# One ring of sixteen row buffers for two expert tables, and one value row in eight summed on VectorE, in a one-core decoder step

## The chip, the cores and the metric

The kernel runs on one core of one Trainium2 chip. The metric is device time in microseconds, as the median over executions. TensorE (PE) multiplies, VectorE (DVE) and ScalarE (ACT) work element by element, GpSimd (POOL) issues the indirect DMAs that gather table rows, and SyncE (SP) issues the plain DMAs.

## The reference, cut to what matters

Two layers of a decoder run on 512 prompt tokens and 64 sample tokens. Layer 0 mixes tokens by latent attention (with 4096 cached keys for each of 8 sample sequences), layer 1 by windowed attention. Behind each comes the expert mixer, which picks for every token 8 x 16 = 128 of 16384 experts, each one row of `u_tab` and one of `v_tab`:

```python
def peer(h, w_q, sub_keys, u_tab, v_tab):
    ...
    best_s, best_pos = lax.top_k(cand_s, PEER_TOPK)
    experts = jnp.take_along_axis(cand_i, best_pos, axis=-1)
    gates = jax.nn.softmax(best_s, axis=-1).astype(h.dtype)
    ...
        u = u_tab[e_b]
        act = jax.nn.gelu(jnp.einsum('td,thkd->thk', x_b, u), approximate=False)
        return jnp.einsum('thk,thkd->td', g_b * act, v_tab[e_b])
```

A row has 1024 float32 numbers, 4 KB. For 128 tokens at a time, "slot" k is the k-th expert of every token: one gather of 128 rows from U, and one from V. Per layer there are 4 prompt tiles of 128 slots and a sample tile of 64 slots (its two halves of partitions take different experts), so 576 slots, 1152 gathers of 524 KB, 604 MB.

## The kernel before

The stages run one after the other: modulation rows, latent attention of the prompt, then `peer` for layer 0, windowed attention, `peer` for layer 1, the final norm. `peer` first computes the queries and picks experts (`peer_keys`), then calls `peer_rows`, which is what the change touches and where most of the time is spent.

`peer_rows` writes out by hand a list of instructions for each engine, indexed by a position `now` from 0 to 588. The engines run their lists side by side and meet only at semaphores.

- **POOL** (L1551) issues the gathers in groups of RG = 8 slots, in the order U0, U1, V0, U2, V1, U3, V2, ... (group numbers). It has a ring of six buffers for U and one of six for V (`ur`, `vr`, `RING = 6`); a gather into slot s first waits until slot s-6 of the same table has been used.
- **DVE** at position `now` multiplies the U rows of slot `now` by the tokens and sums them (`dot`, L1581), which frees the U buffer. Behind the second dot of a group come the coefficients of the group before it (`coefs`, L1591). Between dots it also picks and numbers the experts of the next tile (`rank`, L1252 to L1260; `key_numbers`, L1608 to L1610), and at a tile's end scales and adds its sum (`add`, L1644).
- **ACT** makes the GELU of a group (L1772) and, for slot `now - 10`, a diagonal matrix of its coefficients (L1780), in eight buffers.
- **PE** for slot `now - 12` multiplies this diagonal by the V rows and accumulates in two PSUM banks (`mix`, L1876 and L1877), which frees the V buffer.

In layer 0 the latent attention of the 64 sample tokens over the cache is woven into the same lists (`latent_step`): 72 parts of up to 512 keys, four steps each, spread over positions 0 to 383. PE transposes keys (L1888, L1889), makes scores (L1897 to L1899), transposes probabilities (L1916) and sums values (L1908); DVE takes maxima (L1662) and copies partial sums (L1672); ACT copies and takes exponents; SP loads the cache pages (37.7 MB in all). From position ST = 384 on, the sample tokens' output projection, norm and expert choice follow (`sample_step`); SP loads for it three rows of modulation (L1528), the matrix `w_uv` (L1531) and `w_o`. Each list runs in order, so an engine that waits holds back all that stands behind.

```python
                    for slot in range(g * RG, (g + 1) * RG):
                        if slot >= RU:
                            pool.wait_ge(S_uf, slot - RU + 1)
                        rows(u_tab, ur[slot % RU], slot, u_in[slot % RU])
                if g >= 1:
                    for slot in range((g - 1) * RG, g * RG):
                        if slot >= RV:
                            pool.wait_ge(S_vf, slot - RV + 1)
                        rows(v_tab, vr[slot % RV], slot, v_in[slot % RV])
```

## Time and profile before

| | |
|---|---|
| median of 3 runs (lowest, highest) | 5549.97 us (5547.41, 5565.53) |
| the profiled execution, its span | 5556.81 us, 5554.6 us |
| TensorE clock granted, mean | 0.829 |
| PE, DVE, ACT, POOL busy | 3896.2, 2569.7, 974.8, 2643.8 us |
| layer 0, first gather to last gather | 850.3 to 2847.5 us |
| layer 1, first gather to last gather | 3630.1 to 5522.8 us |
| rows moved by the gathers | 1208 MB of 1381 MB |

The two stretches of gathers make 3890 of the 5555 us. Within them 16 gathers (8 of U, 8 of V) take 24 to 29 us. PE shows as busy for 70% of the span, but matmuls overlap in its pipeline and their ends are modelled, so this is not PE at its peak. The clock is the mean of what the throttle granted, as a share of 2.4 GHz.

### The profile page before, as it was taken

To read this page: it belongs to the slowest core of one execution; us is meant where nothing else is said; L and a number is where in the kernel's file an instruction comes from. 1 tells how busy PE (TensorE), PEld (TensorE's weight loads), DVE (VectorE), ACT (ScalarE), POOL (GpSimd) and SP (SyncE) were. 2 spreads that over 40 slices of the span, in tenths; PEclk is the share of its full clock that TensorE was granted. 3 is DMA by queue.
4 is the path that set the end of the run, shared out by engine and by line. 5 is a ranking of instruction groups with operands and counts; after the bars stand their busy time and mean duration, and the time that the engine had idled before them with its cause. 6 is when DMAs were issued, how large, how long until landed. Compare 5 with 4: busy or idle time off the path is not lost. (4 is left out here: it accounts for less than half of the span.)

```text
span 5554.6 us, 41706 instructions
## 1 busy us (share of the span) xinstructions
PE 3896.2 (70%) x11081; PEld 1879.6 (34%) x11081; DVE 2569.7 (46%) x6419; ACT 974.8 (18%) x2603; POOL 2643.8 (48%) x2407
## 2 busy tenths in 40 slices
PE   2477787888888888676658877846656665666565
PEld 0244443444444444243214543512222222222221
DVE  1125285555554554456422632854444444444433
ACT  0122112333333332111010311100100110100101
POOL 0000005666666666667730000066666666666775
PEclk7799898999999999888878558967877787787788
DMA  9300118998989889999970011178988898898898
GB/s 350 119 6 0 55 56 305 316 337 321 326 313 334 310 314 330 350 349 328 340 270 4 0 51 46 47 264 312 323 317 308 319 330 306 322 325 310 309 340 288
DMA packets 509377, 1381.48 MB, mean 249 GB/s; under 512 B 84466, under 2 KB 176691, under 8 KB 508276
## 3 DMA queue, kind: packets, MB, share of 16 engines
q0 software_dynamic: 331776, 1208.11, 60.5%
q1 hardware_dynamic: 176996, 170.89, 9.6%
q8 instruction: 75, 1.23, 0.1%
q14 instruction: 98, 0.80, 0.0%
q10 hardware_dynamic: 432, 0.44, 0.0%
HBM read 1374.86 MB, written 6.09 MB: 249 GB/s over the span
## 5 line engine op out<-in xcount | busy, mean ns | idle before, releaser
L1876 PE MATMUL bank<-px_v,px_d 128*128 128x512 f32 (+1 forms) x2304 | 1354.0, 673 | 1130.3 <-DMA px_v<-in_peer_v,px_experts 1044.6
L1581 DVE SCALAR_TENSOR_TENSOR px_u<-px_u,h 128x1024 f32<-128x1024 f32 x1152 | 1379.8, 1223 | 1420.1 <-DMA px_u<-in_peer_u,px_experts 1409.1
L1551 POOL DMA_INDIRECT px_u<-in_peer_u,px_experts x1152 | 1271.3, 1104 | 1016.5 <-DVE px_experts L1625 400.1
L1551 POOL DMA_INDIRECT px_v<-in_peer_v,px_experts x1152 | 1320.7, 1146 | 682.4 <-PE bank L1877 417.8
L1877 PE MATMUL bank<-px_v,px_d 128*128 128x512 f32 (+1 forms) x2304 | 1286.5, 642 | 0.0
L1876 PEld LDWEIGHTS bank<-px_v,px_d 128*128 128x128 f32 (+1 forms) x2304 | 442.2, 206 | 1707.5 <-issue 1148.8
L1877 PEld LDWEIGHTS bank<-px_v,px_d 128*128 128x128 f32 (+1 forms) x2304 | 468.9, 204 | 660.2 <-issue 660.2
L1780 ACT ACTIVATE px_d<-ident,px_coef 128x128 f32<-128x128 f32 x1024 | 344.2, 391 | 1401.4 <-DVE px_coef L1591 1384.6
L1386 PE MATMUL bank<-pk_hT,pk_w 128*128 128x512 f32 x512 | 228.4, 600 | 0.0
L1662 DVE TENSOR_REDUCE px_ntop<-bank 128x1 f32<-128x512 f32 (+1 forms) x72 | 46.0, 639 | 387.0 <-PE bank L1899 386.4
L1386 PEld LDWEIGHTS bank<-pk_hT,pk_w 128*128 128x128 f32 x512 | 96.3, 193 | 109.6 <-issue 109.6
L1772 ACT ACTIVATE px_gelus<-px_dots 128x8 f32<-128x8 f32 x144 | 30.0, 208 | 582.0 <-DVE px_u L1581 581.5
L1908 PE MATMUL bank<-px_room 128*128 128x256 f32 x512 | 123.3, 384 | 0.0
L270 PE MATMUL bank<-mr_w,cT 128*9 128x512 f32 x384 | 53.6, 721 | 98.9 <-DMA mr_w<-in_w_mod 98.9
L1013 POOL COPY wt_qs<-qkv 128x1024 f32 x4 | 4.2, 1041 | 241.2 <-POOLq L1056 143.1
L1908 PEld LDWEIGHTS bank<-px_room 128*128 128x128 f32 x512 | 99.7, 195 | 44.0 <-issue 33.5
L993 PE MATMUL bank<-sp_w,sp_hT 128*128 128x512 f32 x240 | 106.5, 604 | 5.9 <-DVE qkv L960 5.1
L1888 PE MATMUL bank<-ident,px_room 128*128 128x128 f32 x512 | 92.6, 283 | 24.3 <-DMA px_room<-in_cache_mla_kpe 24.3
L1304 POOL TENSOR_TENSOR pk_rms_inv<-pk_squares,stat 128x4 f32<-128x4 f32 (+1 forms) x2 | 0.4, 198 | 217.7 <-ACT junk L1315 217.7
L1897 PE MATMUL bank<-px_room,qlT 128*128 128x512 f32 x128 | 77.7, 692 | 26.4 <-ACT px_room L1794 26.4
L1809 ACT COPY px_room<-bank 128x512 f32<-128x512 f32 (+1 forms) x72 | 39.6, 549 | 313.3 <-PE bank L1916 277.8
L1581 DVE DVE_READ_ACCUMULATOR px_u<-px_u,h 128x1 f32 x1152 | 94.0, 82 | 0.0
(350 smaller groups left out, 3899.5 us busy)
## 6 DMA issues: line engine op xcount, KB each, us to landing
mr_w<-in_w_mod SPq DMA_DIRECT2D x24, 2048.0 KB, 20.1
px_room<-in_cache_mla_ckv SPq DMA_DIRECT2D x256, 128.0 KB, 4.1
px_u<-in_peer_u,px_experts POOLq DMA_INDIRECT x1152, 6.3
px_v<-in_peer_v,px_experts POOLq DMA_INDIRECT x1152, 6.1
pk_w<-in_peer_w_q SPq DMA_DIRECT2D x32, 512.0 KB, 3.7
px_room<-in_peer_w_q SPq DMA_DIRECT2D x16, 512.0 KB, 8.4
mod_prompt<-mod_rows SPq DMA_DIRECT2D x4, 1536.0 KB, 6.1
sp_w<-in_swa_w_qkv SPq DMA_DIRECT2D x1, 6144.0 KB, 19.0
```

The source lines that it names most:

```text
L270: last = pe.matmul(bank[STRIPS * (r % 2) + j][strip(j), :], cT[:, c, :], w[r % 2][j][:, c, :], start=(c == 0), stop=(c == DC - 1))
L993: last = pe.matmul(bank[2 + n][:], hT[:, c, :], w[:, c, n * 512:(n + 1) * 512], start=(c == 0), stop=(c == DC - 1))
L1386: last = pe.matmul(wide[:], w[p][:, c, :], hT[:, c, 0:SEQ], start=(c == 0), stop=(c == DC - 1))
L1551: pool.indirect_dma_start(ring[:], None, table, offset(ap=experts[:, slot:slot + 1], axis=0)).then_inc(landed, 16)
L1581: nc.vector.scalar_tensor_tensor(out=u[:], in0=u[:], scalar=1.0, in1=h2[:, tile_of(slot), :], op0=ALU.mult, op1=ALU.mult, accum_out=dots[: ...
L1662: kd.step(nc.vector.tensor_reduce(ntop[:, b % 2, g:g + 1], src, AX_X, ALU.max, negate=True))
L1780: nc.scalar.activation(diag[slot % RD][:, 0:shape.shape[1]], shape[:], ACT.Copy, scale=coef[:, slot % KEEP:slot % KEEP + 1]).then_inc(S_d, 1)
L1876: pe.matmul(bank[0][0:m, :], d[:, 0:m], v[:, 0:512], start=first, stop=last)
L1877: pe.matmul(bank[1][0:m, :], d[:, 0:m], v[:, 512:D], start=first, stop=last).then_inc(S_vf, 1)
L1888: pe.transpose(bank[2 + c][:, j * P:(j + 1) * P], page[:, j, c * P:(c + 1) * P], ident[:])
L1897: pe.matmul(out, qlT[:, 0, b, :], k0, start=True, stop=False)
L1908: last = pe.matmul(bank[7][:, 0:KL], probsT[:, j * P:(j + 1) * P], page[:, j, 0:KL], start=(j == 0), stop=(j == GP - 1))
```

## The change

One ring of 16 buffers takes the place of the two of six. A gather has a place n in the queue (`u_th`, `v_th`), uses buffer n mod 16, and waits until the gather n-16 has been used. Since POOL's order stays (U group, V group, ...), U groups from the second on fall on buffers 8 to 15 and V groups but the last on buffers 0 to 7. In layer 0, for slots under 384, slot 3 of each group of eight is no longer mixed on PE: DVE multiplies its V rows by the coefficients and adds them to `junk` (`weigh`, at position slot + 13), and `add` adds this to PE's sum. ACT and PE leave these 48 slots out. To make room, `cT` is freed after the modulation rows, `num` lies on `ijf`, and `ms` lies on `qlT`, so its load and the two before it wait until the attention over the cache is done.

```diff
-RING = 6
+RING = 16
...
-    DIAG_AT, MIX_AT = 10, 12
+    DIAG_AT, SUM_AT, MIX_AT = 10, 13, 12
...
-    ur = [sbuf(s, tag + f"u{i}", [P, D]) for i in range(RU)]
-    vr = [sbuf(s, tag + f"v{i}", [P, D]) for i in range(RV)]
+    row_buf = [sbuf(s, tag + f"rows{i}", [P, D]) for i in range(RING)]
...
+    u_th = lambda slot: slot if slot < RG else slot // RG * 2 * RG - RG + slot % RG
+    v_th = lambda slot: (slot // RG + 1) * 2 * RG + slot % RG if slot < ALL - RG else slot + ALL
...
+    summed = lambda slot: latent is not None and slot < ST and slot % RG == 3
...
-        ms = sbuf(s, tag + "ms", [P, D])
+        ms = qlT[:, 0].rearrange("p b n -> p (b n)")
...
             sp.wait_ge(S_ex, NTP)
-            for dst, ls, at in ((gate0_s, 0, 2 * D), (shift_s, 1, 0), (ms[:], 1, D)):
+            sp.wait_ge(S_pps, PARTS)
+            for dst, ls, at in ((gate0_s, 0, 2 * D), (shift_s, 1, 0), (ms, 1, D)):
...
-            sp.wait_ge(S_pps, PARTS)
             sp.dma_start(wuv, a["mla_w_uv"][0].rearrange("(c p) h n -> p c (h n)", p=P)).then_inc(S_wuv, 16)
...
+            def gather(table, slot, n):
+                if n >= RING:
+                    freed, slots = released(n - RING)
+                    pool.wait_ge(freed, slots)
+                pool.indirect_dma_start(row_buf[n % RING][:], None, table, offset(ap=experts[:, slot:slot + 1], axis=0)).then_inc(landed[n % RING], 16)
...
+            def weigh(slot):
+                n = v_th(slot)
+                v, scale = row_buf[n % RING], coef[:, slot % KEEP:slot % KEEP + 1]
+                dve.wait_ge(landed[n % RING], landings(n))
+                dve.wait_ge(S_c, slot // RG + 1)
+                if summed_to[slot]:
+                    dve.wait_ge(S_vs, summed_to[slot])
+                if slot % HK < RG:
+                    if slot >= HK:
+                        dve.wait_ge(S_out, 3 * (slot // HK))
+                    nc.vector.tensor_scalar(junk[:], v[:], scale, None, ALU.mult).then_inc(S_vs, 1)
+                else:
+                    nc.vector.scalar_tensor_tensor(out=junk[:], in0=v[:], scalar=scale, in1=junk[:], op0=ALU.mult, op1=ALU.add).then_inc(S_vs, 1)
...
+                if summed(HK * t + 3):
+                    dve.wait_ge(S_vs, summed_to[HK * (t + 1)])
+                    for n in range(2):
+                        nc.vector.tensor_tensor(junk[:, n * 512:(n + 1) * 512], bank[n][:], junk[:, n * 512:(n + 1) * 512],
+                                                ALU.add).then_inc(S_both, 1)
+                    dve.wait_ge(S_both, 2 * t + 2)
+                    nc.vector.tensor_tensor(junk[:], junk[:], g, ALU.mult).then_inc(S_out, 2)
...
+                if now >= SUM_AT and now - SUM_AT < ALL and summed(now - SUM_AT):
+                    weigh(now - SUM_AT)
...
-                    diagonal(now - DIAG_AT)
+                    if not summed(now - DIAG_AT):
+                        diagonal(now - DIAG_AT)
...
-                    mix(now - MIX_AT)
+                    if not summed(now - MIX_AT):
+                        mix(now - MIX_AT)
```

POOL's queue in layer 0, gathers 12 to 21 of the layer, before. `px0_u` and `px0_v` are the two rings; `px0_u_free` and `px0_v_free` count used rows.

```order
L1551 DMA px0_u2<-in_peer_u,px0_experts 128x1024 [waits px0_u_free]
L1551 DMA px0_u3<-in_peer_u,px0_experts 128x1024 [waits px0_u_free]
L1551 DMA px0_v0<-in_peer_v,px0_experts 128x1024
L1551 DMA px0_v1<-in_peer_v,px0_experts 128x1024
L1551 DMA px0_v2<-in_peer_v,px0_experts 128x1024
L1551 DMA px0_v3<-in_peer_v,px0_experts 128x1024
L1551 DMA px0_v4<-in_peer_v,px0_experts 128x1024
L1551 DMA px0_v5<-in_peer_v,px0_experts 128x1024
L1551 DMA px0_v0<-in_peer_v,px0_experts 128x1024 [waits px0_v_free]
L1551 DMA px0_v1<-in_peer_v,px0_experts 128x1024 [waits px0_v_free]
```

The same queue with the change, gathers 30 to 39 (the end of U group 2 and V group 1). `px0_v_summed` counts the rows that DVE has summed.

```order
L1558 DMA px0_rows14<-in_peer_u,px0_experts 128x1024 [waits px0_u_free]
L1558 DMA px0_rows15<-in_peer_u,px0_experts 128x1024 [waits px0_u_free]
L1558 DMA px0_rows0<-in_peer_v,px0_experts 128x1024 [waits px0_v_free]
L1558 DMA px0_rows1<-in_peer_v,px0_experts 128x1024 [waits px0_v_free]
L1558 DMA px0_rows2<-in_peer_v,px0_experts 128x1024 [waits px0_v_free]
L1558 DMA px0_rows3<-in_peer_v,px0_experts 128x1024 [waits px0_v_summed]
L1558 DMA px0_rows4<-in_peer_v,px0_experts 128x1024 [waits px0_v_free]
L1558 DMA px0_rows5<-in_peer_v,px0_experts 128x1024 [waits px0_v_free]
L1558 DMA px0_rows6<-in_peer_v,px0_experts 128x1024 [waits px0_v_free]
L1558 DMA px0_rows7<-in_peer_v,px0_experts 128x1024 [waits px0_v_free]
```

The order of the gathers is the same. What moved is the buffer: the seventh and eighth of a group took the buffer of the first and second of that same group, and now every gather takes that of its own place one group of its table earlier; the fourth of V waits for DVE.

PE's list in layer 0 between two steps of the latent attention, before (`v_in` and, with the change, `rows_in` are the landings by buffer; the `px_room` rows are steps of the latent attention).

```order
L1876 MATMUL bank<-px_v,px_d 128x512 [waits v_in0,px0_diag_ready]
L1877 MATMUL bank<-px_v,px_d 128x512
L1916 MATMUL bank<-ident,px_room 128x128 [waits px0_probs_ready]
L1916 MATMUL bank<-ident,px_room 128x128 x3
L1876 MATMUL bank<-px_v,px_d 128x512 [waits v_in1,px0_diag_ready]
L1877 MATMUL bank<-px_v,px_d 128x512
L1888 MATMUL bank<-ident,px_room 128x128 [waits px0_kv_in2]
```

The same place with the change.

```order
L1915 MATMUL bank<-px_rows,px_d 128x512 [waits rows_in2,px0_diag_ready]
L1916 MATMUL bank<-px_rows,px_d 128x512
L1955 MATMUL bank<-ident,px_room 128x128 [waits px0_probs_ready]
L1955 MATMUL bank<-ident,px_room 128x128 x3
L1927 MATMUL bank<-ident,px_room 128x128 [waits px0_kv_in2]
```

The pair of matmuls for the fourth slot of the group is gone from between the transposes of probabilities and the transposes of keys. Of DVE's list nothing is taken, and one instruction in each group is added.

## Rows read from the trace of the kernel before

**Rows 1.** Windows: four busy pairs per engine, clock, DMA share, GB/s; latent attention first.
```profile
900.00:2200.00 1300.00, 1112.70 (x3349) 554.70 (x3347) 673.97 (x1381) 419.40 (x903) 821.32 (x728) 0.93 0.91 323
2230.00:2600.00 370.00, 273.42 (x800) 134.98 (x800) 206.59 (x496) 51.22 (x178) 249.37 (x219) 0.87 0.96 339
2640.00:2850.00 210.00, 141.52 (x293) 45.77 (x292) 82.88 (x148) 21.03 (x80) 146.18 (x137) 0.85 0.94 341
3680.00:5270.00 1590.00, 973.71 (x1915) 411.63 (x1916) 733.32 (x1427) 170.65 (x552) 1081.17 (x958) 0.79 0.89 315
5300.00:5500.00 200.00, 126.33 (x256) 41.91 (x256) 84.32 (x153) 18.30 (x72) 144.54 (x131) 0.83 0.94 341
```
**Rows 2.** Windows again: a slice behind position 384, one in the sample tile.
```profile
2363.00:2502.00 139.00, 104.58 (x394) 59.06 (x393) 82.30 (x246) 21.10 (x82) 91.02 (x79) 0.88 0.99 348
2641.00:2780.00 139.00, 87.80 (x179) 29.05 (x177) 62.52 (x110) 13.67 (x54) 99.39 (x93) 0.83 0.95 343
```
**Rows 3.** Groups by line, POOL, 3680 to 5270 us: count, busy us, mean ns, idle before.
```profile
L1551 POOL DMA_INDIRECT px_v<-in_peer_v,px_experts x480 | 556.3, 1159 | 250.3 <-PE bank L1877 136.6 <-issue 113.6
L1551 POOL DMA_INDIRECT px_u<-in_peer_u,px_experts x478 | 525.0, 1098 | 261.9 <-DVE px_u L1581 134.5 <-issue 127.3
```
**Rows 4.** Timeline of POOL, one group of layer 1: start, duration, instruction, idle before.
```profile
4199.45 0.94 POOL L1551 DMA_INDIRECT px_u<-in_peer_u,px_experts  x1 [0.30 <-issue]
...
4205.66 0.94 POOL L1551 DMA_INDIRECT px_u<-in_peer_u,px_experts  x1 [0.30 <-issue]
4207.20 0.94 POOL L1551 DMA_INDIRECT px_u<-in_peer_u,px_experts  x1 [0.59 <-DVE px_u L1581]
4211.59 1.75 POOL L1551 DMA_INDIRECT px_u<-in_peer_u,px_experts  x1 [3.46 <-DVE px_u L1581]
4213.65 0.94 POOL L1551 DMA_INDIRECT px_v<-in_peer_v,px_experts  x1 [0.30 <-issue]
4214.89 1.98 POOL L1551 DMA_INDIRECT px_v<-in_peer_v,px_experts  x1 [0.30 <-issue]
...
4225.45 0.94 POOL L1551 DMA_INDIRECT px_v<-in_peer_v,px_experts  x1 [1.32 <-PE bank L1877]
4226.69 0.94 POOL L1551 DMA_INDIRECT px_u<-in_peer_u,px_experts  x1 [0.30 <-issue]
```
**Rows 5.** Timeline of DVE there: the dot of the row issued at 4199.45.
```profile
4205.63 1.29 DVE L1581 SCALAR_TENSOR_TENSOR px_u<-px_u,h 128x1024 f32<-128x1024 f32 x1 [15.19 <-DMA px_u<-in_peer_u,px_experts]
```
**Rows 6.** Groups by line, POOL, 900 to 2200 us (latent attention).
```profile
L1551 POOL DMA_INDIRECT px_v<-in_peer_v,px_experts x366 | 420.9, 1150 | 236.3 <-PE bank L1877 152.1 <-issue 84.2
L1551 POOL DMA_INDIRECT px_u<-in_peer_u,px_experts x362 | 400.8, 1107 | 240.7 <-DVE px_u L1581 147.6 <-issue 93.1
```
**Rows 7.** Waits of POOL, 5300 to 5500 us: total, times, longest.
```profile
POOL px_v L1551 <- PE bank L1877: 20.1, 16, 2.2
```
**Rows 8.** Groups by line, PE, 900 to 2200 us.
```profile
L1876 PE MATMUL bank<-px_v,px_d 128*128 128x512 f32 x726 | 409.1, 647 | 162.5 <-DMA px_v<-in_peer_v,px_experts 154.5 <-ACT px_d L1780 8.0
L1877 PE MATMUL bank<-px_v,px_d 128*128 128x512 f32 x727 | 396.4, 628 | 0.0
```
**Rows 9.** SP's load of `w_uv`, and by tile `px_room`: its first matmuls, landings.
```profile
2200.91 0.40 SPq L1531 DMA_DIRECT2D px_room<-in_mla_w_uv  x1
L1934 PE MATMUL bank<-px_room x64: 222/222/270, 2214.8 to 2218.5; 128*64 128x64 f32 x64
px_room<-in_mla_w_uv SPq DMA_DIRECT2D x1, 1024.0 KB, 8.9
```
**Rows 10.** Waits of DVE, 900 to 2200 us: total, times, longest.
```profile
DVE px_ntop L1662 <- PE bank L1899: 380.0, 48, 15.7
```
**Rows 11.** Groups by line, DVE, 3680 to 5270 us.
```profile
L1581 DVE SCALAR_TENSOR_TENSOR px_u<-px_u,h 128x1024 f32<-128x1024 f32 x479 | 571.3, 1224 | 848.9 <-DMA px_u<-in_peer_u,px_experts 845.1
```

More of the change, by code:

```diff
@@ L9 @@
+import itertools
 from contextlib import ExitStack, contextmanager
@@ L143, in tiles @@
             body(NTP, 1)
-        landed = [[nc.alloc_semaphore(name=f"{table}_in{i}") for i in range(RING)] for table in "uv"]
+        landed = [nc.alloc_semaphore(name=f"rows_in{i}") for i in range(RING)]
         scratch = nc.dram_tensor("swa_scratch", (DB, DS, H, HD), F32).ap()
         mod_rows = nc.dram_tensor("mod_rows", (DB + 1, 4, 3 * D), F32).ap()
-        setup(nc, a, sbuf, sem, bank, x, ident, cT, stat)
-        modulation_rows(nc, a, sbuf, sem, bank, cT, mod_rows)
+        with nc.sbuf_tensor("cT", [P, DC, DB + 1], F32) as cT:
+            setup(nc, a, sbuf, sem, bank, x, ident, cT, stat)
+            modulation_rows(nc, a, sbuf, sem, bank, cT, mod_rows)
         kept = ExitStack()
@@ L1417, in peer_rows @@
     RG = 8
[L1418 removed]
+    RD = 8
     KEEP = 4 * RG
@@ L1437, in peer_rows @@
     pair = sbuf(s, tag + "pair", [P, NS])
-    num = sbuf(s, tag + "num", [P, 2, HK])
+    num = ijf
     hot = mod[0][:, 0:2 * D].rearrange("p (k i) -> p k i", i=TOPK)
     bvt, bpt = ranks["all_best"], ranks["all_places"]
-    u_in, v_in = landed
-    landings = lambda slot, ring: 16 * (layer * (ALL // ring) + slot // ring + 1)
-    names = "u_free v_free gelu coef diag_ready out_step experts_ready rank_step const_in shifted exp_ready gate_step"
-    (S_uf, S_vf, S_g, S_c, S_d, S_out, S_ex, S_rank, S_in, S_sub, S_exp, S_gate) = [sem(tag + n) for n in names.split()]
+    u_th = lambda slot: slot if slot < RG else slot // RG * 2 * RG - RG + slot % RG
+    v_th = lambda slot: (slot // RG + 1) * 2 * RG + slot % RG if slot < ALL - RG else slot + ALL
+    landings = lambda n: 16 * (layer * (2 * ALL // RING) + n // RING + 1)
+    names = "u_free v_free v_summed gelu coef diag_ready out_step experts_ready rank_step const_in shifted exp_ready gate_step both"
+    (S_uf, S_vf, S_vs, S_g, S_c, S_d, S_out, S_ex, S_rank, S_in, S_sub, S_exp, S_gate, S_both) = [sem(tag + n) for n in names.split()]
     u_tab, v_tab = a["peer_u"].rearrange("l e d -> (l e) d"), a["peer_v"].rearrange("l e d -> (l e) d")
@@ L1450, in peer_rows @@
     tile_of = lambda slot: min(slot // HK, NTP)
+    summed = lambda slot: latent is not None and slot < ST and slot % RG == 3
+    summed_to = [0, *itertools.accumulate(int(summed(slot)) for slot in range(ALL))]
+    mixed_to = [slot - n for slot, n in enumerate(summed_to)]
     gate_s = mod[1][:, 2 * D:3 * D] if latent is None else None
@@ L1549, in _, with released @@
         def _(pool):
-            def rows(table, ring, slot, landed):
-                pool.indirect_dma_start(ring[:], None, table, offset(ap=experts[:, slot:slot + 1], axis=0)).then_inc(landed, 16)
+            def gather(table, slot, n):
[3 more added lines that the diff above has]
+                pool.indirect_dma_start(row_buf[n % RING][:], None, table, offset(ap=experts[:, slot:slot + 1], axis=0)).then_inc(landed[n % RING], 16)
+            def released(n):
+                if n in u_slot:
+                    return S_uf, u_slot[n] + 1
+                slot = v_slot[n]
+                return (S_vs, summed_to[slot + 1]) if summed(slot) else (S_vf, mixed_to[slot + 1])
+            u_slot = {u_th(slot): slot for slot in range(ALL)}
+            v_slot = {v_th(slot): slot for slot in range(ALL)}
             for g in range(GROUPS + 1):
@@ L1562, in _ @@
                     for slot in range(g * RG, (g + 1) * RG):
-                        if slot >= RU:
-                            pool.wait_ge(S_uf, slot - RU + 1)
-                        rows(u_tab, ur[slot % RU], slot, u_in[slot % RU])
+                        gather(u_tab, slot, u_th(slot))
                 if g >= 1:
                     for slot in range((g - 1) * RG, g * RG):
-                        if slot >= RV:
-                            pool.wait_ge(S_vf, slot - RV + 1)
-                        rows(v_tab, vr[slot % RV], slot, v_in[slot % RV])
+                        gather(v_tab, slot, v_th(slot))
         @block.vector
@@ L1639, in add @@
             def add(t, g, rows):
[L1640 removed]
+                dve.wait_ge(S_vf, mixed_to[min(HK * (t + 1), ALL)])
                 if t:
                     dve.wait_ge(S_out, 3 * t)
[L1643 to L1645 removed]
+                if summed(HK * t + 3):
[5 more added lines that the diff above has]
+                    nc.vector.tensor_tensor(junk[:], junk[:], g, ALU.mult).then_inc(S_out, 2)
+                else:
+                    for n in range(2):
+                        nc.vector.tensor_tensor(junk[0:rows, n * 512:(n + 1) * 512], bank[n][0:rows, :],
+                                                g[0:rows, n * 512:(n + 1) * 512], ALU.mult).then_inc(S_out, 1)
                 dve.wait_ge(S_out, 3 * t + 2)
@@ L1777, in diagonal @@
                     act.wait_ge(S_c, slot // RG + 1)
-                if slot >= RD:
-                    act.wait_ge(S_vf, slot - RD + 1)
-                nc.scalar.activation(diag[slot % RD][:, 0:shape.shape[1]], shape[:], ACT.Copy,
+                n = mixed_to[slot]
+                if n >= RD:
+                    act.wait_ge(S_vf, n - RD + 1)
+                nc.scalar.activation(diag[n % RD][:, 0:shape.shape[1]], shape[:], ACT.Copy,
                                      scale=coef[:, slot % KEEP:slot % KEEP + 1]).then_inc(S_d, 1)
```

22 lines of the change are left out of this document (9 added, 13 removed).

## The prediction

> **What bounds the kernel now.** I read the page first (busy time: no engine is near its span), then windows over the two stretches in which expert rows are gathered, since these hold 3890 of 5555 us. There the 16 DMA engines have the largest share: 0.91 in the latent attention of layer 0, 0.96 behind it, 0.89 in the prompt tiles of layer 1, and 0.94 in both sample tiles [rows 1]. The reader is to see that the DMA is nearly full and not full, and that the rate rises and falls with the share (315 GB/s at 0.89, 348 at 0.99 [rows 1, 2]).
>
> Next I ask who holds the missing tenth. POOL issues all gathers, in one order. In layer 1's stretch it has 958 of them in 1590 us, so 16, one group of U and one of V, take 1590 / 958 x 16 = 26.6 us [rows 1]. POOL's time in this is 1081.3 us of issue, 1.13 us each; 240.9 us of short gaps that wait for nothing, 0.30 us each; and 271.1 us of waits for a buffer, half on DVE's dots and half on PE's mixing [rows 3, 4]. That sums to the stretch: POOL never rests but for buffers. The waits come to 271.1 / 958 x 16 = 4.5 us a group. Without them 16 gathers cost POOL 16 x (1.13 + 0.30) = 22.9 us.
>
> The timeline shows where they sit. Six U gathers go out 1.24 us apart; the seventh waits for the dot of the first of the same group, the eighth for that of the second, behind an expert pick on DVE (3.46 us); then seven V gathers, and the eighth waits for PE [rows 4]. A row issued at 4199.45 is taken up by DVE at 4205.63 [rows 4, 5]: 6.2 us under way. A ring of six is used up before the first row is back and multiplied. The same holds in the latent attention, harder: 299.7 us of waits on 728 gathers, 6.6 us a group [rows 6], of 28.6.
>
> **The change part by part.**
>
> *Sixteen buffers.* A gather now waits for the one of its own place a whole group of its table earlier, which is 16 places up the queue, issued over 20 us before; its row lands after 6.2 us and is used 1.3 us later, or, for a V row, once the row lands, since its diagonal was made before. So both kinds of wait go, and what is late next is the DMA: if POOL took 22.9 us a group, the DMA would have to move in it what takes 0.89 x 26.6 = 23.6 us of its time [rows 1]. DMA binds, by a little, and POOL stands just below. No stretch sits at 1.00; the fullest is at 0.99 and the sample tiles, where POOL still waits on PE (20.1 us in 200 [rows 7]), at 0.94 and 0.95 [rows 1, 2]. I take 0.97 for layer 1, between them, since POOL has only 3% to spare to fill a gap with. Bounds: 0.94 and 1.00.
>   - Layer 1, prompt tiles, 3630 to 5300: 1670 x (1 - 0.89 / 0.97) = 138 us (bounds 89 and 184).
>   - Layer 1, sample tile, 5300 to 5523: 223 x (1 - 0.94 / 0.97) = 7 us (0 and 13).
>   - Layer 0, sample tile, 2640 to 2847: the same, 6 us (0 and 12).
>   - Layer 0, latent attention, 850 to 2204: here the DMA also carries the cache, already in its 0.91. I take 0.965, a touch lower, as the engines here go in step: 1354 x (1 - 0.91 / 0.965) = 77 us (43 and 122).
>   - Between, 2204 to 2640: to 0.975, 436 x (1 - 0.96 / 0.975) = 7 us (0 and 17).
>
>   Sum 235 us, bounds 132 and 348.
>
> *One V row in eight on DVE.* It takes 48 slots off PE. A slot's mixing is (409.1 + 396.4) / 363 = 2.2 us of PE [rows 8], so 107 us of work, 100 of it in the 45 slots of the window. PE in this window is busy 1112.7 of 1300 us and waits 154.5 for V rows to land [rows 1, 8], which leaves 3% idle for other reasons. At my new length of 1300 x 0.91 / 0.965 = 1226 us, PE without this part would be busy 91% and with it (1112.7 - 100) / 1226 = 83%. I price it at nothing by itself; it is the room that lets the 77 us above happen. If the DMA did not bind it would be worth up to its 107 us. DVE gains 48 operations on two 128x1024 inputs, 1.3 us each as a dot [rows 5], 62 us; DVE is at 674 of 1300 [rows 1], so they lie in its idle time. Behind each stand, on DVE, the next dots and the score maxima on which PE waits later; 1.3 us once in 28 is covered by rings of eight. POOL's wait at the fourth V gather is for a row summed after the dot of a U row issued 11 gathers before, at least 15 us, against 6.2 + 1.3 + 1.3 us. That is free, and with DVE's own lateness of some us still so.
>
> *Tile ends.* `add` gets one more pass, so PE's next tile starts some 1.2 us later, three times: 4 us at most, hidden by the ring; I take 0.
>
> *Loads moved.* Six loads of 256 KB now stand in front of `w_uv` on SP's queue. It was issued at 2200.9, took 8.9 us to land and was wanted at 2214.8 [rows 9]: 5 us of room. 1.5 MB at the 339 GB/s of that stretch are 4.6 us if they have the DMA to themselves, 9 if they share it evenly with gathers, and the six issues take time as well. I put it at 3 us on PE, bounds 0 and 12.
>
> *Freed `cT`, shared `num`.* Addresses alone: nothing.
>
> Net: 235 - 3 = 232 us. The profiled execution took 5556.8 us (span 5554.6), so 5325; the median of the runs is 5550.0, 7 lower, so 5318. I say 5320 us, 4.1% less.
>
> **A rule that speaks against.** An issue takes 0.94 us, and 1.75 or 1.98 when it falls beside DVE's dots [rows 4]; the mean is 1.13 in both stretches [rows 3, 6]. The sum takes this mean as it is. The Trainium skill, GPSIMD Engine Reference, section Specifications, gives the reason: the engine's SBUF interfaces are shared with VectorE and contend with its instructions on two SBUF inputs; dots and the added sums are such. By that rule a faster cycle puts the same dots into less time and slows each issue, which is the second rival.
>
> **The rivals.**
> - *Only part of the gain (0.22).* Something in step binds before the DMA does, most likely in the latent attention, where DVE already waits 380.0 us for PE's scores [rows 10]; or the share stays at the sample tiles' 0.94. With that everywhere the gain is 132 us: 5418. For: no stretch of pure gathers exceeds 0.95 [rows 2]. Against: POOL waits on PE there.
> - *POOL slowed by DVE (slower, 0.04).* Place: each issue beside a dot. If the mean issue went from 1.13 to 1.42 us, a group would cost POOL 16 x 1.72 = 27.5 us, 0.9 over today's 26.6, over 144 groups 130 us: 5680. It decides from a mean of 1.36 us (16 x 1.66 = 26.6). For: 1.98 us exists. Against: with dots on DVE for 571.3 of 1590 us, 36%, the mean is 1.13 [rows 3, 11], and the change raises that share by a tenth of itself.
> - *No change (0.04).* The idle tenth belongs to the DMA engines themselves, which get uneven work, and POOL's waits only mirror it: 5550. Or the ring does not act as one: U and V keep eight fixed buffers each, and were eight no better than six, the time would stay. Against: 0.99 was held for 139 us, though there one byte in seven is of plain loads (79 gathers of 0.524 MB are 41 of 48 MB), and 0.95 with gathers alone [rows 2].
> - *POOL binds, at full share (0.12).* The DMA takes all that POOL issues, 8.4 MB in 22.9 us or 366 GB/s. Then layer 1 gains its upper bound and layer 0 nearly: 5230. The Trainium skill, DMA: Bandwidth & Descriptors, section Bandwidth, gives two limits: about 358 GB/s for HBM per core, and 425 measured with one core alone. By the first, 8.4 MB take 23.4 us and this rival falls; by the second it stands.
>
> **How the numbers follow.** Forecast as worked out: 0.58; the others as above. The range takes the forecast's own spread (5265 to 5375, shares of 0.955 to 0.985) and reaches to the partial gain and near the full one: 5245 to 5425. A measurement of this kernel can tell a difference over about 0.3%, 17 us. Faster by more: 0.58 + 0.22 + 0.12 = 0.92; within: 0.04; slower: 0.04.
>
> **What would show it.** Right: POOL's waits on L1581 and L1877 of today nearly gone in layer 1's windows, the mean issue below 1.2 us, a DMA share of 0.96 or more and some 345 GB/s, 16 gathers in 24.0 to 24.6 us; in the latent attention 27 us, PE busy about 83%, its waits for V rows still there. Wrong: waits that stay with sixteen buffers, or a mean issue of 1.3 us and a share still under 0.92. Then the ring was not what held POOL.

## The result, and the profile after

The changed kernel takes 5055.1 us (median of 4 runs, 5049.0 to 5057.0) beside 5555.5 us before (4 runs): a ratio of 0.910, 95% interval 0.908 to 0.912. I had forecast 5320 us in a range of 5245 to 5425, so the sign was right and the gain, 500 us, over twice the 232 that I had summed. The profiled execution took 5054.5 us, its span 5052.7, which is 501.9 us less than before. By stage, from the start of the first and last gather of each layer in the timeline:

| stretch | before | after | difference | forecast |
|---|---|---|---|---|
| up to the first gather | 850.3 | 848.5 | -1.8 | 0 |
| layer 0, first to last gather | 1997.2 | 1751.4 | -245.8 | -87 |
| between the layers | 782.6 | 791.9 | +9.3 | 0 |
| layer 1, first to last gather | 1892.7 | 1621.6 | -271.1 | -145 |
| after the last gather | 31.8 | 39.3 | +7.5 | 0 |

The same timelines give the time of 16 gathers (one U group and one V group), counting the 1152 gathers of a layer in queue order:

| stretch, in groups of 16 gathers | before | after | difference in all | forecast |
|---|---|---|---|---|
| layer 0, latent attention (48) | 28.5 | 24.3 | -202 | -77 |
| layer 0, behind it up to slot 511 (16) | 27.1 | 26.2 | -15 | -4 |
| layer 0, sample tile (8) | 24.5 | 20.9 | -29 | -6 |
| layer 1, prompt tiles (64) | 26.5 | 22.7 | -239 | -138 |
| layer 1, sample tile (8) | 24.8 | 20.8 | -33 | -7 |

The two stretches behind the last gathers grew by 9.3 and 7.5 us: with sixteen buffers the gathers run further ahead of the work on their rows. With two rings of six (the second experiment) they are 783 and 32 us, as before the change.

The page of the kernel after, the total busy times and the 40 slices of DMA:

```profile
span 5052.7 us, 41329 instructions
...
PE 3784.7 (75%) x10889; PEld 1836.4 (36%) x10889; DVE 2634.7 (52%) x6470; ACT 962.0 (19%) x2555; POOL 2635.0 (52%) x2407
...
DMA  9400024999999999999981001229999999999998
GB/s 345 169 6 0 34 67 138 389 385 386 393 343 385 380 355 366 384 375 318 396 305 46 5 15 57 60 73 360 346 398 349 356 393 367 353 392 373 353 401 322
```

Windows over the kernel after, columns as in [rows 1]: latent attention, behind it, layer 0's sample tile, layer 1's prompt tiles, its sample tile.

```profile
900.00:2100.00 1200.00, 1062.92 (x3372) 538.18 (x3371) 769.56 (x1488) 416.50 (x892) 904.42 (x777) 0.95 1.01 375
2100.00:2420.00 320.00, 240.24 (x713) 125.23 (x713) 200.38 (x487) 48.16 (x170) 228.31 (x205) 0.86 0.98 359
2450.00:2590.00 140.00, 107.27 (x211) 32.67 (x210) 72.44 (x131) 16.04 (x63) 107.70 (x107) 0.84 1.01 396
3450.00:4830.00 1380.00, 982.47 (x1946) 414.76 (x1944) 746.99 (x1441) 173.17 (x559) 1083.92 (x972) 0.84 0.98 369
4850.00:5000.00 150.00, 111.81 (x226) 35.18 (x224) 76.34 (x138) 15.81 (x63) 115.25 (x115) 0.88 1.02 403
```

The shares stand at 0.98 to 1.02, as if the DMA were full everywhere; yet at shares that close together it moves 359 to 403 GB/s. (The stages of layer 0 also carry smaller loads, so they compare less well than those of layer 1, 369 and 403.) A share is the time that the packets took, summed and divided by the span of 16 engines. It can exceed 1, and it need not be work.

POOL's groups by line say who was. First layer 1, 3450 to 4830 us (columns as in [rows 3]):

```profile
L1558 POOL DMA_INDIRECT px_rows<-in_peer_v,px_experts x484 | 583.5, 1206 | 147.6 <-issue 138.4 <-PE bank L1916 9.1
L1558 POOL DMA_INDIRECT px_rows<-in_peer_u,px_experts x488 | 501.3, 1027 | 148.8 <-issue 148.8
```

The same groups in the latent attention, 900 to 2040 us:

```profile
L1558 POOL DMA_INDIRECT px_rows<-in_peer_v,px_experts x373 | 449.4, 1205 | 130.5 <-issue 101.3 <-PE bank L1916 15.3 <-DVE junk L1607 10.4
L1558 POOL DMA_INDIRECT px_rows<-in_peer_u,px_experts x376 | 423.7, 1127 | 134.4 <-issue 111.0 <-DVE px_rows L1592 23.4
```

In layer 1 the 271.1 us of waits of [rows 3] are 9.1. What is left is issue: 972 gathers of (583.5 + 501.3) / 972 = 1.116 us, gaps of (138.4 + 148.8) / 972 = 0.295 us, and 0.009 us of waits; 16 times their sum is 22.7 us, the whole cycle. POOL hardly waits for a buffer any more, so its own pace is the bound.

A view that the forecast did not use shows what the DMA did: the median time from issue to landing, in layer 1 from 3700 to 4800 us. Before, then after:

```profile
px_v<-in_peer_v,px_experts POOLq DMA_INDIRECT x328, 6.0
```

```profile
px_rows<-in_peer_v,px_experts POOLq DMA_INDIRECT x390, 6.3
```

At 315 and at 370 GB/s a row is under way equally long. Had the DMA been the bound at 370, I would expect gathers to queue and land later, as they do in a kernel below.

In the latent attention the waits went from 299.7 us in 1300 [rows 6] to 49.1 in 1140, 10.4 of them for the rows that DVE sums. In the timeline of the kernel after the issues of a group follow each other at 1.24 us, each behind the 0.30 us gap, with no wait at the seventh:

```profile
4112.04 0.94 POOL L1558 DMA_INDIRECT px_rows<-in_peer_v,px_experts  x1 [0.30 <-issue]
4113.28 0.93 POOL L1558 DMA_INDIRECT px_rows<-in_peer_v,px_experts  x1 [0.30 <-issue]
4114.52 0.94 POOL L1558 DMA_INDIRECT px_rows<-in_peer_u,px_experts  x1 [0.30 <-issue]
```

PE in the latent attention, the waits of the kernel after (total, times, longest; 900 to 2040 us):

```profile
PE bank L1915 <- DMA px_rows<-in_peer_v,px_experts: 68.7, 27, 8.4
PE bank L1936 <- ACT px_room L1832: 26.0, 10, 8.1
PE bank L1973 <- DMA px_room<-in_mla_w_uv: 19.8, 1, 19.8
```

The waits for V rows went from 154.5 us [rows 8] to 68.7, and PE is at 1062.92 of 1200 us, 89%. The last line is the moved load: PE waits 19.8 us for it.

### The profile page after: what moved, and what is told of

The parts are those of the page before. It is cut to its first block and busy times, and to the rows that moved or that the text cites. A ratio compares the mean times of both kernels' runs of the same rounds, so it can differ in the third digit from the quotient of the medians.

```text
span 5052.7 us, 41329 instructions
## 1 busy us (share of the span) xinstructions
PE 3784.7 (75%) x10889; PEld 1836.4 (36%) x10889; DVE 2634.7 (52%) x6470; ACT 962.0 (19%) x2555; POOL 2635.0 (52%) x2407
## 5 line engine op out<-in xcount | busy, mean ns | idle before, releaser
L1592 DVE SCALAR_TENSOR_TENSOR px_rows<-px_rows,h 128x1024 f32<-128x1024 f32 x1152 | 1380.4, 1225 | 1002.1 <-DMA px_rows<-in_peer_u,px_experts 988.7
L1915 PE MATMUL bank<-px_rows,px_d 128*128 128x512 f32 (+1 forms) x2208 | 1283.1, 666 | 678.6 <-DMA px_rows<-in_peer_v,px_experts 629.8
L1558 POOL DMA_INDIRECT px_rows<-in_peer_u,px_experts x1152 | 1231.1, 1069 | 774.4 <-DVE px_experts L1652 401.1
L1558 POOL DMA_INDIRECT px_rows<-in_peer_v,px_experts x1152 | 1352.4, 1174 | 417.3 <-issue 317.7
L1916 PE MATMUL bank<-px_rows,px_d 128*128 128x512 f32 (+1 forms) x2208 | 1221.8, 637 | 0.0
L1915 PEld LDWEIGHTS bank<-px_rows,px_d 128*128 128x128 f32 (+1 forms) x2208 | 420.7, 204 | 1233.1 <-issue 1056.2
L1916 PEld LDWEIGHTS bank<-px_rows,px_d 128*128 128x128 f32 (+1 forms) x2208 | 444.5, 201 | 627.2 <-issue 627.2
L1818 ACT ACTIVATE px_d<-ident,px_coef 128x128 f32<-128x128 f32 x976 | 329.4, 391 | 1166.6 <-DVE px_coef L1618 1132.1
L1927 PE MATMUL bank<-ident,px_room 128*128 128x128 f32 x512 | 89.9, 278 | 24.3 <-DMA px_room<-in_cache_mla_kpe 24.3
```

The lines of the kernel that those rows point to most:

```text
L1558: pool.indirect_dma_start(row_buf[n % RING][:], None, table, offset(ap=experts[:, slot:slot + 1], axis=0)).then_inc(landed[n % RING], 16)
L1592: nc.vector.scalar_tensor_tensor(out=u[:], in0=u[:], scalar=1.0, in1=h2[:, tile_of(slot), :], op0=ALU.mult, op1=ALU.mult, accum_out=dots[: ...
L1818: nc.scalar.activation(diag[n % RD][:, 0:shape.shape[1]], shape[:], ACT.Copy, scale=coef[:, slot % KEEP:slot % KEEP + 1]).then_inc(S_d, 1)
L1915: pe.matmul(bank[0][0:m, :], d[:, 0:m], v[:, 0:512], start=first, stop=last)
L1916: pe.matmul(bank[1][0:m, :], d[:, 0:m], v[:, 512:D], start=first, stop=last).then_inc(S_vf, 1)
L1927: pe.transpose(bank[2 + c][:, j * P:(j + 1) * P], page[:, j, c * P:(c + 1) * P], ident[:])
```

## The experiments

After the result my theory was: the ring gives layer 1's gain and a part of layer 0's; the sum on DVE is needed for the rest, since PE would bind in the latent attention without it; and POOL's own pace is now the limit. The first three runs take the change apart.

**The ring alone.**

```diff
-    summed = lambda slot: latent is not None and slot < ST and slot % RG == 3
+    summed = lambda slot: False
```

> The changed kernel with all V rows mixed on PE again; the ring of sixteen stays. POOL-bound theory (now both layers run at POOL's own pace, 16 x (issue + 0.30)): layer 1 as in the changed kernel, 22.7 us for 16 gathers, since nothing of it differs there. In the latent attention PE would be busy (1062.9 + 95) / 1200 = 97% at the changed kernel's pace, so PE takes over as the bound and 16 gathers take 25.5 to 26 us instead of 24.4: 5100 to 5130 us. Rival (the ring did it all, the sum on DVE buys nothing): 5050 to 5060.

Measured: 5041.1 us (5036.9 to 5049.4), ratio 0.908 [0.906, 0.909]. That is 14 us under the changed kernel, with intervals that overlap: the sum gains nothing. The latent attention takes 24.2 us a group, where I had expected 25.5 to 26. One window of it shows how PE bears this. The kernel after:

```profile
900.00:2040.00 1140.00, 1011.04 (x3238) 514.97 (x3237) 742.94 (x1446) 406.22 (x862) 871.49 (x749) 0.95 1.01 375
```

The ring alone, that window, and then its group of mixing matmuls on PE by line:

```profile
900.00:2040.00 1140.00, 1080.67 (x3465) 549.39 (x3464) 693.91 (x1410) 424.54 (x917) 867.35 (x754) 0.98 1.01 377
```

```profile
L1915 PE MATMUL bank<-px_rows,px_d 128*128 128x512 f32 x744 | 393.1, 610 | 28.0 <-DMA px_rows<-in_peer_v,px_experts 27.9
```

PE carries 95% instead of 89%, and its waits for V rows shrink from 68.7 to 27.9 us. Its granted clock is 0.98 instead of 0.95 of 2.4 GHz (0.93 before [rows 1]), and a mixing matmul takes 610 ns, where it took 647 before [rows 8]. PE's work fitted. My theory's part about PE fell.

**The sum alone**, two rings of six as before, everything else of the change kept (the moved loads too).

```diff
-RING = 16
+RING = 12
...
+    R = RING // 2
+    u_at = lambda slot: slot % R
+    v_at = lambda slot: R + slot % R
```

> Two rings of six as before, but one V row in eight of layer 0 summed on DVE. Theory: layer 1 as before, 26.6 us for 16 gathers; in the latent attention the wait for the sixth-last V row shortens a little as PE is relieved: 5500 to 5540 us. Rival (PE was what held the latent attention): layer 0 gains near what it gained in the whole change, 245 us: about 5310.

Measured: 5603.8 us (5594.7 to 5609.5), ratio 1.009 [1.007, 1.011]: 0.9% slower, where I had expected a small gain. Layer 1 is as before (26.5 us a group); layer 0 takes 2044.9 us, 48 more: 29.3 us a group in the latent attention, 27.6 behind it. POOL's waits in the latent attention, 900 to 2040 us, are all still there:

```profile
L1559 POOL DMA_INDIRECT px_rows<-in_peer_v,px_experts x308 | 353.2, 1147 | 217.6 <-PE bank L1913 147.5 <-issue 70.1
L1559 POOL DMA_INDIRECT px_rows<-in_peer_u,px_experts x311 | 343.0, 1103 | 228.5 <-DVE px_rows L1590 149.2 <-issue 79.3
```

PE fell to 910 of 1140 us, and it gave nothing: less work on PE did not make POOL's buffers come free sooner. 39 of the 48 us lie in the first 48 groups, before PE's wait for the moved loads reaches POOL; its waits for buffers grew there from 6.5 to 7.4 us a group. So most of it comes from buffers that are freed later, and at most 9 us from the loads.

**Two rings of seven**, with the sum; the same edit as the last with `RING = 14`.

> Two rings of seven, with the sum on DVE. If only POOL's waits count: the seventh gather of a group waits for nothing new, the eighth for the dot of the first, which was issued 8.7 us earlier and needs 6.2 + 1.3 us, more behind an expert pick (3.4 us); one wait of 1 to 3 us stays in a group: 23.5 to 24.5 us in layer 1, 5130 to 5220 us in all. Rival (how many gathers are under way sets the DMA rate, step by step): half of the gain is left out, about 5300.

Measured: 5134.8 us (5123.5 to 5153.3), ratio 0.925 [0.923, 0.928]; 23.2 us a group in layer 1 (23.5 to 24.5 expected), 24.9 in the latent attention. One more buffer for each table brings 84% of what sixteen shared ones bring (421 of 500 us). The waits of 134.5 and 136.6 us [rows 3] were for rows issued within the same burst of eight; the seventh goes out six issues, some 7.4 us, behind the first, the eighth seven, and with seven buffers only the eighth needs a row of its own burst, a little later than that row lands and is used. POOL in layer 1, 3700 to 4800 us:

```profile
L1559 POOL DMA_INDIRECT px_rows<-in_peer_v,px_experts x378 | 450.2, 1191 | 133.1 <-issue 103.4 <-PE bank L1913 29.7
L1559 POOL DMA_INDIRECT px_rows<-in_peer_u,px_experts x383 | 401.3, 1048 | 116.8 <-issue 116.8
```

**Half the bytes.** This asks whether the DMA binds at a share of 0.98. Each gather fetches rows of 512 numbers (of other table rows, so this kernel computes something else); the second half of each buffer is set to zero once in front of each layer's lists. The number of gathers and all work on PE and DVE stay.

```diff
-    u_tab, v_tab = a["peer_u"].rearrange("l e d -> (l e) d"), a["peer_v"].rearrange("l e d -> (l e) d")
+    u_tab, v_tab = a["peer_u"].rearrange("l e (h d) -> (l e h) d", h=2), a["peer_v"].rearrange("l e (h d) -> (l e h) d", h=2)
...
-                pool.indirect_dma_start(row_buf[n % RING][:], None, table, offset(ap=experts[:, slot:slot + 1], axis=0)).then_inc(landed[n % RING], 16)
+                pool.indirect_dma_start(row_buf[n % RING][:, 0:512], None, table, offset(ap=experts[:, slot:slot + 1], axis=0)).then_inc(landed[n % RING], 16)
```

> The changed kernel, each gather fetches rows of 512 numbers (from another place of the table) into the first half of the buffer, the second half is zero: half the bytes, the same number of issues. Theory that POOL binds: layer 1 stays at 22 to 22.7 us for 16 gathers, and the time within 2% of 5055. Rival (the DMA binds, only at a higher rate than I took): 16 gathers fall to what PE and DVE allow, 17 to 19 us, and the time to 4600 to 4800.

Measured: 5077.3 us in a single run, no faster than the kernel after; about 9 us of it pass before the first gather, where the buffers are set to zero. Windows over 3700 to 4800 us, layer 1's prompt tiles. The kernel before, then the kernel after:

```profile
3700.00:4800.00 1100.00, 670.21 (x1321) 283.07 (x1319) 514.75 (x1007) 118.38 (x381) 742.20 (x659) 0.79 0.88 315
```

```profile
3700.00:4800.00 1100.00, 784.24 (x1547) 331.21 (x1548) 592.43 (x1141) 136.79 (x443) 863.38 (x777) 0.84 0.98 370
```

Half the bytes:

```profile
3700.00:4800.00 1100.00, 759.35 (x1504) 321.32 (x1504) 581.70 (x1125) 133.66 (x432) 869.84 (x756) 0.83 0.64 180
```

And its landing times in this window:

```profile
px_rows<-in_peer_v,px_experts POOLq DMA_INDIRECT x379, 3.7
```

756 gathers against 777. With half the bytes rows land in 3.7 us instead of 6.3, and POOL issues no faster (its mean issue is even longer, 1.152 us against 1.111; why is open), so the DMA had not held it. And the share of 0.98 became 0.64, not 0.49: a gather engages the DMA engines for a time that half the bytes do not halve. Only one stretch gained clearly, slots 384 to 511 of layer 0: 24.3 us a group against 26.2.

**Half the dots.** Every dot runs over 512 of its 1024 numbers; half of the product is left out, in both layers.

```diff
-                nc.vector.scalar_tensor_tensor(out=u[:], in0=u[:], scalar=1.0, in1=h2[:, tile_of(slot), :], op0=ALU.mult, op1=ALU.mult,
+                nc.vector.scalar_tensor_tensor(out=u[:, 0:512], in0=u[:, 0:512], scalar=1.0, in1=h2[:, tile_of(slot), 0:512], op0=ALU.mult, op1=ALU.mult,
```

> The changed kernel with dots over the first 512 of 1024 numbers of each U row, which leaves half of that product out. Theory (an issue on POOL runs slow beside a DVE instruction with two SBUF inputs): the mean issue in layer 1 falls from 1.11 to 1.03 us or less and 16 gathers from 22.7 to 21.0 to 21.5 us, the time to 4900 to 4970. Rival (the slow issues have another cause, such as descriptors that wait for the DMA): the mean issue stays at 1.10 or more and the time at 5055, since DVE is not the bound.

Measured: 4883.5 us in a single run. The same window, and POOL's groups in it:

```profile
3700.00:4800.00 1100.00, 863.75 (x1704) 355.53 (x1703) 420.01 (x1228) 148.32 (x486) 841.15 (x850) 0.86 1.02 405
```

```profile
L1558 POOL DMA_INDIRECT px_rows<-in_peer_v,px_experts x424 | 427.5, 1008 | 129.2 <-issue 112.2 <-PE bank L1916 16.8 <-DVE px_rows L1592 0.3
L1558 POOL DMA_INDIRECT px_rows<-in_peer_u,px_experts x426 | 413.9, 972 | 129.9 <-issue 125.0 <-DVE px_rows L1592 4.9
```

The mean issue fell from 1.111 to 0.990 us, 16 gathers from 22.7 to 20.7 us, more than I had expected. DVE's dots stretch POOL's issues. Here the dots are shorter as well; the next kernel keeps their length.

**Tokens in PSUM.** In layer 1 the token tile is copied once per tile to PSUM (two tiles of 1024 numbers, on banks 2 to 5), and each dot reads one input from SBUF and one from PSUM.

```diff
+                tokens = h2[:, tile_of(slot), :]
+                if layer == 1:
+                    t, tokens = tile_of(slot), bank[8 + tile_of(slot) % 2][:]
+                    if slot % HK == 0:
+                        if t >= 2:
+                            dve.wait_ge(S_uf, HK * (t - 1))
+                        nc.vector.tensor_copy(tokens, h2[:, t, :]).then_inc(S_tok, 1)
+                        dve.wait_ge(S_tok, t + 1)
...
-                nc.vector.scalar_tensor_tensor(out=u[:], in0=u[:], scalar=1.0, in1=h2[:, tile_of(slot), :], op0=ALU.mult, op1=ALU.mult,
+                nc.vector.scalar_tensor_tensor(out=u[:], in0=u[:], scalar=1.0, in1=tokens, op0=ALU.mult, op1=ALU.mult,
```

> The changed kernel, but in layer 1 the token tile that the dots read lies in PSUM (one copy per tile), so a dot has one SBUF input instead of two and lasts as long. Theory: issues in layer 1 stay near 0.94 us beside dots, and 16 gathers fall from 22.7 to the DMA's pace of the sample tile, 21.0 us: 4940 to 4970 us in all. Rival (dots slow POOL whatever they read, or the DMA was already the bound at 22.7): 5045 to 5060.

Measured: 4918.9 us (4911.1 to 4927.5), ratio 0.885 [0.882, 0.887], 136 us under the kernel after and below the 4940 that I had expected at best. Five views of it: the dots' group (3450 to 4700 us), the window of layer 1, POOL's groups and a landing time in that window, and from the timeline one issue that runs beside a dot:

```profile
L1604 DVE SCALAR_TENSOR_TENSOR px_rows<-px_rows,wide 128x1024 f32<-128x1024 f32 x487 | 576.4, 1217 | 503.2 <-DMA px_rows<-in_peer_u,px_experts 497.0
```

```profile
3700.00:4800.00 1100.00, 857.15 (x1709) 355.43 (x1708) 644.08 (x1241) 151.18 (x493) 815.76 (x855) 0.88 1.02 407
```

```profile
L1562 POOL DMA_INDIRECT px_rows<-in_peer_v,px_experts x430 | 411.6, 957 | 141.3 <-issue 105.3 <-PE bank L1928 36.0
L1562 POOL DMA_INDIRECT px_rows<-in_peer_u,px_experts x425 | 404.3, 951 | 143.0 <-issue 106.5 <-DVE px_rows L1604 36.6
```

```profile
px_rows<-in_peer_v,px_experts POOLq DMA_INDIRECT x430, 11.2
```

```profile
4202.74 1.21 DVE L1604 SCALAR_TENSOR_TENSOR px_rows<-px_rows,wide 128x1024 f32<-128x1024 f32 x1
4203.14 0.94 POOL L1562 DMA_INDIRECT px_rows<-in_peer_u,px_experts  x1 [0.31 <-DVE px_rows L1604]
```

A dot is as long as before (1.217 us, [rows 11]: 1.224), yet an issue beside it takes 0.94 us where it could take 1.75 or 1.98 [rows 4]. One pair of lines is an example; the timelines of this window give the count. In the kernel before, 212 issues began while a dot ran and overlapped it by more than 0.1 us, and 127 of them took over 1.2 us; in the kernel after, 129 of 301. With the tokens in PSUM it is none of 393, and the longest takes 0.95. So what stretched them was the second SBUF input, not DVE's being busy. The rule that the prediction took from the Trainium skill, GPSIMD Engine Reference, section Specifications, agrees with this. Why some issues beside a dot were stretched and others not is not shown.

Waits for buffers come back, 72.6 us in 1100, and here rows land late: 11.2 us against 6.3. This is what a queue in the DMA would look like. The 40 slices of this kernel's page say the same; in layer 1 none exceeds 409 GB/s:

```profile
GB/s 345 184 6 0 34 56 71 385 384 380 392 366 359 396 374 353 357 383 358 360 392 188 5 0 30 65 58 161 409 404 409 409 403 409 398 409 409 403 409 317
```

**The same under six buffers.** The tokens' edit on the kernel before.

> The kernel before, with its two rings of six, and only the tokens of layer 1 in PSUM. Theory (POOL's issues and its waits for buffers made the cycle, not the DMA's 0.89): issues fall from 1.13 to 0.95 us, of which the waits give back a part, so 16 gathers of layer 1 fall from 26.6 to 23.7 to 25 us, the time to 5440 to 5500. Rival (the latency of a row and its use set the cycle whatever an issue costs): layer 1 stays at 26 us or more, 5520 or more.

Measured: 5477.3 us in a single run. POOL, 3700 to 4800 us:

```profile
L1555 POOL DMA_INDIRECT px_v<-in_peer_v,px_experts x348 | 334.4, 961 | 246.0 <-PE bank L1889 165.2 <-issue 80.8
L1555 POOL DMA_INDIRECT px_u<-in_peer_u,px_experts x345 | 329.2, 954 | 191.9 <-DVE px_u L1593 101.6 <-issue 90.3
```

693 gathers in 1100 us are 25.4 us a group: issues of 0.957, gaps of 0.247, together 19.3, and waits of 266.8 / 693 x 16 = 6.2. Issues that are 2.8 us a group cheaper gain only 1.2, since waits of 4.5 became 6.2. Here the ring holds most of it back, and the pace of issue hides in part behind it.

**Something small on POOL.** Two runs put one instruction in front of every gather of layer 1 in the kernel after. First a memset of one column:

```diff
+                if layer == 1:
+                    nc.gpsimd.memset(tick[:, n:n + 1], 0.0)
```

> The changed kernel with one small memset on POOL (0.10 us in the profile of the changed kernel, and a gap) in front of each of the 1152 gathers of layer 1. Theory that POOL's own pace is the bound: each costs its full 0.15 to 0.4 us, 16 gathers of layer 1 go from 22.7 to 25 to 29 us, the time up by 170 to 460 us; layer 0 unchanged. Rival (POOL keeps pace with something else, its gaps are slack): the time stays within 1% of 5055.

Measured: 5052.5 us in a single run, no difference. The group shows why this run told nothing: 0.118 us each, and the gap in front of a gather shrank from 0.30 to 0.19 us, so the memset ran inside it (3700 to 4800 us):

```profile
L1561 POOL DMA_INDIRECT px_rows<-in_peer_v,px_experts x385 | 467.1, 1213 | 73.6 <-issue 73.6
...
L1560 POOL MEMSET px_tick<- 128x1 f32 x773 | 91.0, 118 | 0.3
```

So an add, which is longer:

```diff
+                if layer == 1:
+                    nc.gpsimd.tensor_tensor(tick[:, n:n + 1], stat[:, 3:4], stat[:, 3:4], ALU.add)
```

> As the run with the memset, but the extra operation is an add of 0.20 us instead of 0.12 us; the memset fitted exactly into the 0.30 us gap ahead of an issue (0.12 + 0.19). Theory (POOL's pace is the bound of layer 1): 0.20 + 0.19 us is 0.09 us more than the gap, 16 gathers of layer 1 go from 22.7 to 24.1 us and the time up by 90 to 110 us, 5145 to 5165. Rival (POOL has slack): 5055.

Measured: 5340.1 us in a single run, 285 us more than the kernel after and far over what I expected: the add takes 0.338 us in the mean. Its median is 0.205, but 65 of 668 take over 0.7 us, the longest 1.8; I had reckoned with 0.20 for each. The same window and group:

```profile
3700.00:4800.00 1100.00, 678.31 (x1343) 284.30 (x1341) 496.67 (x965) 114.84 (x376) 986.75 (x1337) 0.80 0.90 319
```

```profile
L1560 POOL TENSOR_TENSOR px_tick<-stat 128x1 f32<-128x1 f32 x668 | 226.0, 338 | 12.6
```

This run shows what the share means. It has a ring of sixteen and no waits for buffers in this window, and it looks like the kernel before: a share of 0.90 at 319 GB/s, where before had 0.88 at 315. The share followed the pace at which POOL issued, whatever slowed it.

**Two loads in the latent attention.** The load of `w_uv`, for which PE waits 19.8 us, put back in front of the three loads on SP's queue:

```diff
+            sp.dma_start(wuv, a["mla_w_uv"][0].rearrange("(c p) h n -> p c (h n)", p=P)).then_inc(S_wuv, 16)
             for dst, ls, at in ((gate0_s, 0, 2 * D), (shift_s, 1, 0), (ms, 1, D)):
...
-            sp.dma_start(wuv, a["mla_w_uv"][0].rearrange("(c p) h n -> p c (h n)", p=P)).then_inc(S_wuv, 16)
```

> The changed kernel with w_uv loaded ahead of the six modulation loads instead of behind them. PE waited 19.8 us for it at position 387. Theory: that wait is on the way to the end, since POOL's next V buffers hang on it: 5035 to 5045 us. Rival (the rings of eight cover it): 5050 to 5060.

Measured: 5055.6 us (5044.5 to 5067.0), ratio 0.910 [0.908, 0.912]: no gain. The wait is gone and another stands there, PE's waits from 1950 to 2100 us:

```profile
PE bank L1915 <- DMA px_rows<-in_peer_v,px_experts: 33.5, 3, 20.2
```

PE was ahead of the gathers there, so what it no longer waits for the weights it waits for rows. The rival came true. And four buffers instead of two for the halves of the query weight, behind the latent attention, where PE waits for them and the cycle is still 26.2 us:

```diff
-        wq = [room[:, 5632 + i * 1024:6656 + i * 1024].rearrange("p (c n) -> p c n", c=DC) for i in range(2)]
+        WR = 4
+        wq = [room[:, at:at + 1024].rearrange("p (c n) -> p c n", c=DC) for at in (5632, 6656, 0, 1024)]
```

> The changed kernel with four buffers instead of two for the query weights and keys of the sample tile's expert choice. Between positions 432 and 480 PE waited 29.6 us for these loads, which take 11.8 us to land, and POOL waited 33 us for PE. Theory (that is what keeps 16 gathers at 26.4 us there): 15 to 30 us less, 5025 to 5040 us. Rival (the DMA is the bound there, since it also carries 9 MB of weights): within 5 us of 5055.

Measured: 5049.7 us (5046.2 to 5065.8), ratio 0.910 [0.908, 0.911]: no clear gain, and the 15 to 30 us that I had expected are not there. PE's wait for these loads (2000 to 2430 us) fell from 29.6 to 12.9 us, and its waits for V rows grew from 48.5 to 78.2.

**Together**: the ring without the sum, the tokens in PSUM in layer 1, and both loads.

> Four edits together: ring of sixteen with all V rows mixed on PE, the tokens of layer 1 in PSUM, w_uv loaded first, four buffers for query weights. If the gains add (14 for no sum on DVE, 136 for PSUM, 0 for w_uv, 15 to 30 for the buffers): 4875 to 4890 us. Rival (they overlap, since the DMA is at its own limit now): 4905 to 4920.

Measured: 4906.5 us (5 runs, 4900.5 to 4909.7), ratio 0.884 [0.883, 0.886]. That cannot be told from the tokens in PSUM alone, 0.885 [0.882, 0.887]: the medians differ by 12 us, but so do those of the kernel before as it ran beside each of the two (5549.8 and 5561.8). The gains do not add up; nothing beyond the tokens in PSUM is shown.

## Why the prediction was right and wrong

**Waits for buffers, right.** Both kinds went: 271.1 us in 1590 became 9.1 in 1380, and seven buffers and six with faster issues behave as the same account says (ring waits plus issues plus gaps make the cycle). The waits of 4.5 us a group were worth 3.7, not 4.5, since a gather that need not wait has a gap of its own (gaps went from 4.0 to 4.7 us a group); the prediction's 22.9 already held these gaps. The fourth V gather's wait, priced free, was 10.4 us in 1140.

**POOL's own pace, right.** I worked out 22.9 us a group without waits; layer 1 came to 22.7.

**"What is late next is the DMA", wrong, and this is the step that failed.** I wrote that "the DMA would have to move in it what takes 0.89 x 26.6 = 23.6 us of its time", took a ceiling share of 0.97, and multiplied every stretch by a quotient of shares. That treats the busy share as work, fixed per byte. It is not: in the same window of layer 1 the share was 0.64 at 180 GB/s (half rows), 0.88 at 315, 0.90 at 319, 0.98 at 370 and 1.02 at 407, and V rows landed in 3.7, 6.0, 6.0, 6.3 and 11.2 us. Between 315 and 407 GB/s the rate grows by 29% and the share by 16%; that the share holds time in which an engine waits under a packet is my reading, not shown. With a share of 0.89 there was not a tenth in reserve but at least 92 of 407 GB/s, 23%. Taken by POOL's pace instead, layer 1's 64 prompt groups give 64 x (26.6 - 22.9) = 237 us, against 239 measured and the 138 I put down. In the latent attention I had 77 us and the run 202, for the same reason: waits of 6.5 us a group fell to 1.1, while issues and gaps grew by 1.2. The two sample tiles gave 33 and 29 us where I had 7 and 6.

**The rival "POOL binds, at full share"** had the mechanism and a chance of 0.12, but its time, 5230, was wrong by the same step: it named 366 GB/s and 22.9 us a group, and then let layer 1 gain only 184 us, what a share of 1.00 allows. Beside it I had named two figures of the Trainium skill, DMA: Bandwidth & Descriptors, section Bandwidth: about 358 GB/s for HBM per core, and 425 measured with one core alone. The traces of this one core are above the first, 369 GB/s over 1380 us and 407 over 1100; the second was not reached in any of the windows.

**The sum on DVE**, priced at 0, was worth nothing (the ring alone is as fast), but my reason for keeping it, "the room that lets the 77 us above happen", was wrong. PE without it stood at 95%, where I had 91, and kept up. PE with it stood at 89% in place of 83, since the same rows passed in less time than I had summed.

**Moved loads**: I gave 3 us on PE, bounds 0 and 12. PE waited 19.8 us, above the bound; on the way to the end it cost nothing that the run with the load in front could tell.

**The rival "POOL slowed by DVE"** names a true mechanism, but the change hardly moved it. The mean issue in layer 1 was 1.129 us before and 1.116 after, though DVE's busy share there rose from 46 to 54% [rows 1]. In the latent attention it did rise, from 1.130 to 1.167 us, some 28 us in all over 48 groups, far from the rival's 1.36. (The kernel without the added sums has 1.159 there.) That it binds shows in what taking it away in layer 1 gives, 136 us.

**Open.** Slots 384 to 511 stay at 26.2 us a group with a share of 0.98 at 359 GB/s. There POOL still waits 3.9 us a group for buffers, mostly for PE, which in turn waits for weights and rows. Neither the early load of `w_uv` nor four weight buffers changed the cycle (26.0 us each), but half the bytes did, 24.3 us with waits of 0.9. So here the bytes under way matter; this is one run, and the chain behind it is not shown. As for the fastest windows, at 407 GB/s a group takes 20.6 us, of which issues and gaps are 19.2; the landing time of 11.2 us and the slices that stop at 409 GB/s there, at half dots and in the last kernel alike, point to the DMA as the next bound. No run with faster issues still tests it.

## What to carry to other kernels

A DMA share of 0.9 beside an engine that issues every transfer was no ceiling here. Write out the issuer's cycle (issues, gaps, waits), and look at the landing time: it stayed at 6 us while there was room and rose to 11 when the rate stopped growing. A run with half the bytes tells issuer and DMA apart. Make a ring as long as the burst that fills it, so that the issuer never waits for something that it issued in the same burst; the step from six to seven buffers a table was 84% of the gain here. When GpSimd issues gathers beside VectorE operations on two SBUF inputs, try one of the inputs in PSUM.
